# Output projection and gate stage: one tile's work emitted next to the following tile's, on two sets of buffers

**Profiler page.** How to read it: one execution, slowest core, us unless ns; L and a number is a source line. 1 busy time by engine, 2 the same in 40 slices (tenths; PEclk the granted TensorE clock), 3 DMA queues, 4 the chain that set the end, 5 groups by cost and what they waited for, 6 DMA issues and landing times.

```text
span 4933.3 us, 84056 instructions; the slowest of 8 cores (4907.3 to 4933.3 us)
## 1 busy us (share of the span) xinstructions
PE 3029.3 (61%) x18004; PEld 1516.5 (31%) x18004; DVE 1684.6 (34%) x5089; ACT 1377.4 (28%) x3064; POOL 258.3 (5%) x236
## 2 busy tenths in 40 slices
PE   2667765666665569744437667656666455696444
PEld 1333333333332324322123333333333223342221
DVE  2333332333324434322233333323333244342232
ACT  2323432344422222111124323423444122221111
POOL 0000000000000011110000000000000000111000
PEclk9666566755566669877765566575555666798777
DMA  2200000000020024400020000000000200344000
GB/s 87 20 10 1 10 1 15 3 4 4 4 19 3 3 24 39 64 5 1 1 36 1 10 10 1 1 15 6 4 4 1 18 3 3 30 40 62 22 22 26
DMA packets 168405, 77.60 MB, mean 16 GB/s; under 512 B 143895, under 2 KB 162021, under 8 KB 167909
## 3 DMA queue, kind: packets, MB, share of 16 engines
q0 software_dynamic: 157312, 49.16, 9.7%
q1 hardware_dynamic: 10597, 23.06, 1.5%
HBM read 112.95 MB, written 8.41 MB: 25 GB/s over the span
## 4 chain that ended last, share of the span: by engine, by line
PE 51%; DVE 18%; issue 12%; ACT 10%; DMA 4%; POOL 2%; DVEq 1%; ACTq 0%; SPq 0%; POOLq 0%
PE ps L217 39%; PE ps L216 10%; ACT arena L225 7%; DVE arena L243 7%; DVE arena L234 5%; DVE arena L231 3%; PE ps L221 3%; DMA arena<-w_in 3%; ACT arena L230 2%; POOL arena L234 2%; DVEq L115 1%; ACT arena L226 1%; DVE ps L247 1%; DVE arena L239 1%; DVE arena L238 1%
## 5 line engine op out<-in xcount | busy, mean ns | idle before, releaser
L217 PE MATMUL ps<-arena 128*128 128x512 bf16 (+12 forms) x11876 | 2430.5, 353 | 367.5 <-DMA arena<-w_in 161.0
L217 PEld LDWEIGHTS ps<-arena 128*128 128x128 bf16 (+5 forms) x11876 | 1072.6, 111 | 1234.8 <-issue 729.2
L216 PE MATMUL ps<-arena 128*128 128x65 bf16 (+1 forms) x4848 | 643.9, 265 | 585.5 <-ACT arena L225 534.8
L225 ACT ACTIVATE arena<-ps 128x512 bf16<-128x512 f32 (+5 forms) x896 | 499.6, 563 | 1157.5 <-PE ps L217 1085.0
L221 PE MATMUL ps<-arena 128*128 128x128 bf16 (+1 forms) x1280 | 199.1, 291 | 942.8 <-ACT arena L230 421.8
L216 PEld LDWEIGHTS ps<-arena 128*128 128x128 bf16 x4848 | 367.4, 120 | 1140.3 <-issue 1126.4
L243 DVE SCALAR_TENSOR_TENSOR arena<-ps,arena 128x256 f32<-128x256 f32 (+3 forms) x960 | 356.6, 384 | 983.4 <-PE ps L217 558.2
L243 DVE SCALAR_TENSOR_TENSOR arena<-arena,ps 128x512 f32<-128x512 f32 (+2 forms) x320 | 237.1, 741 | 931.8 <-PE ps L217 550.5
L225 ACT ACTIVATE arena<-arena 128x128 bf16<-128x128 f32 (+2 forms) x870 | 305.9, 355 | 775.5 <-DVE arena L243 576.4
L221 PEld LDWEIGHTS ps<-arena 128*128 128x128 bf16 (+1 forms) x1280 | 124.2, 136 | 1033.0 <-issue 1027.7
L230 ACT ACTIVATE arena<-ps 128x128 bf16<-128x128 bf16 (+6 forms) x496 | 176.1, 388 | 843.2 <-PE ps L221 421.9
(11 more groups left out here) (26 smaller groups left out, 352.8 us busy)
## 6 DMA issues: line engine op xcount, KB each, us to landing
arena<-w_in POOLq DMA_DIRECT2D x96, 256.0 KB, 4.4
arena<-x SPq DMA_DIRECT2D x16, 512.0 KB, 13.5
out<-arena SPq DMA_DIRECT2D x16, 512.0 KB, 2.6
arena<-w_out POOLq DMA_DIRECT2D x4, 1024.0 KB, 11.9
arena<-w_ple_gate POOLq DMA_DIRECT2D x4, 1024.0 KB, 18.7
arena<-scr SPq DMA_DIRECT2D x2, 1536.0 KB, 8.5
arena<-w_in POOLq DMA_DIRECT2D x16, 128.0 KB, 4.3
arena<-w_br_a POOLq DMA_DIRECT2D x16, 128.0 KB, 4.6
```

Source lines behind the costliest of these rows:

```text
L216: return S.add('pe', lambda h: h.matmul(out, lhsT, rhs, start=start, stop=stop, skip_group_check=True), reads, writes)
L217: return S.add('pe', lambda h: h.matmul(out, lhsT, rhs, start=start, stop=stop), reads, writes)
L225: return S.add('act', lambda h: h.activation(out=out, in_=in_, func=func, bias=bias, scale=scale), reads, writes)
```

**Timings so far.**

| what | value |
|---|---|
| time, median of 2 runs (lowest to highest) | 4981.77 us (4937.35 to 5026.2) |
| the profiled execution's own time, and its span | 4934.87 us, 4933.3 us |
| spans of the 8 cores | 4907.3 to 4933.3 us |
| mean granted TensorE clock by core | 0.672 to 0.674 of full speed |
| busy share of the span: PE, DVE, ACT, POOL | 61%, 34%, 28%, 5% |
| first and last residual add of the stage on GpSimd | starts at 2095.3 and 4912.8 us, 32 in all, 2337 ns each |

**Task.**

```python
for l in range(DEPTH):                     # DEPTH = 2
    ...                                    # three mixers, merged by gates
    x = x + rms_norm(y @ w_out[l], norm_post[l])
    x = x + jax.nn.sigmoid(x @ w_ple_gate[l]) * (p[l] @ w_ple_proj[l])
```

**Patch.** The body of the tile loop is split in two functions. `m2_stageA` holds the `w_out` matmuls, the norm, the residual add and the cast; `m2_stageB` holds the transposes, the gate and the projection. The loop adds `m2_stageA(t + 1)` ahead of `m2_stageB(t)`. Tile t uses PSUM banks 0 to 3 when t is even and 4 to 7 when it is odd; `t1`, the bf16 tile, `x1T` and the statistics columns exist twice, and the bf16 tile now lies in `hn`. Stage B handles its two halves of 512 columns one after the other: both gate halves go to the same bank, both projection halves to another, and tanh and the two elementwise operations are issued per half.

```diff
-        V2 = ps_t[:, 0:2, :].rearrange("p a b -> p (a b)")
-        G2 = ps_t[:, 2:4, :].rearrange("p a b -> p (a b)")
-        P2 = ps_t[:, 4:6, :].rearrange("p a b -> p (a b)")
-        for t in range(NT):
+        t1s = [t1, Tg]
+        Tgs = [f32(512), f32(512)]
+        t2s = [f32(512), f32(512)]
+        x1Ts = [x1T, b16(8, 128)]
+
+        def m2_stageA(t):
+            p = t % 2
+            vb = 4 * p
+            V2 = ps_t[:, vb:vb + 2, :].rearrange("p a b -> p (a b)")
             for half in range(2):
                 for kc in range(8):
                     lhs = y2buf[:, kc, t * 128:(t + 1) * 128] if kc < 7 else hT[:, 0, t * 128:(t + 1) * 128]
-                    mm(PS(half), lhs, wout[:, kc, half * 512:(half + 1) * 512], kc == 0, kc == 7, ['y2', 'wout'], [('ps', half)])
-            act(junk, V2, AF.Square, [('ps', 0), ('ps', 1), 'junk'], ['junk', 'stat'], accum=stat[:, 0:1])
-            rsqrt_newton(stat[:, 16:17], stat[:, 0:1], 1, 1.0 / D_, 4.0 * EPS, RK, stat[:, 64:66], stati)
-            stt(t1, V2, stat[:, 16:17], gpost, ALU.mult, ALU.mult, [('ps', 0), ('ps', 1), 'stat', 'gpost'], ['t1'])
-            tt('pool', xres[:, t, :], xres[:, t, :], t1, ALU.add, [('x', t), 't1'], [('x', t)])
-            cp('act', x1b, xres[:, t, :], [('x', t)], ['x1b'])
+                    mm(PS(vb + half), lhs, wout[:, kc, half * 512:(half + 1) * 512], kc == 0, kc == 7, ['y2', 'wout'],
+                       [('ps', vb + half)])
+            R = [('st2', p)]
+            act(junk, V2, AF.Square, [('ps', vb), ('ps', vb + 1), 'junk'], ['junk'] + R, accum=stat[:, p:p + 1])
+            rsqrt_newton(stat[:, 16 + p:17 + p], stat[:, p:p + 1], 1, 1.0 / D_, 4.0 * EPS, R, stat[:, 64 + 2 * p:66 + 2 * p],
+                         stati[:, p:p + 1])
+            stt(t1s[p], V2, stat[:, 16 + p:17 + p], gpost, ALU.mult, ALU.mult, [('ps', vb), ('ps', vb + 1), 'gpost'] + R, [('t1', p)])
+            tt('pool', xres[:, t, :], xres[:, t, :], t1s[p], ALU.add, [('x', t), ('t1', p)], [('x', t)])
+            cp('act', hn[p], xres[:, t, :], [('x', t)], [('hn', p)])
+
+        def m2_stageB(t):
+            p = t % 2
+            vb = 4 * p
+            gb = vb + 2
+            pbk = vb + 3
             for kc in range(8):
-                tr(PSB(6)[:, kc * 128:(kc + 1) * 128], x1b[:, kc * 128:(kc + 1) * 128], ['x1b', 'ident'], [('ps', 6)])
-            cp('dve', x1T, PSB(6).rearrange("p (a b) -> p a b", b=128), [('ps', 6)], ['x1T'])
+                tr(PSB(vb)[:, kc * 128:(kc + 1) * 128], hn[p][:, kc * 128:(kc + 1) * 128], [('hn', p), 'ident'], [('ps', vb)])
+            cp('dve', x1Ts[p], PSB(vb).rearrange("p (a b) -> p a b", b=128), [('ps', vb)], [('x1T', p)])
             for half in range(2):
                 for kc in range(8):
-                    mm(PS(2 + half), x1T[:, kc, :], wpg[:, kc, half * 512:(half + 1) * 512], kc == 0, kc == 7, ['x1T', 'wpg'], [('ps', 2 + half)])
+                    mm(PS(gb), x1Ts[p][:, kc, :], wpg[:, kc, half * 512:(half + 1) * 512], kc == 0, kc == 7, [('x1T', p), 'wpg'],
+                       [('ps', gb)])
                 for kc in range(2):
-                    mm(PS(4 + half), pTl[:, kc, t * 128:(t + 1) * 128], wpp[:, kc, half * 512:(half + 1) * 512], kc == 0, kc == 1,
-                       ['pTl', 'wpp'], [('ps', 4 + half)])
-            act(Tg, G2, AF.Tanh, [('ps', 2), ('ps', 3)], ['Tg'], scale=0.5)
-            stt(t1, Tg, 1.0, P2, ALU.add, ALU.mult, ['Tg', ('ps', 4), ('ps', 5)], ['t1'])
-            stt(xres[:, t, :], t1, 0.5, xres[:, t, :], ALU.mult, ALU.add, ['t1', ('x', t)], [('x', t)])
+                    mm(PS(pbk), pTl[:, kc, t * 128:(t + 1) * 128], wpp[:, kc, half * 512:(half + 1) * 512], kc == 0, kc == 1,
+                       ['pTl', 'wpp'], [('ps', pbk)])
+                act(Tgs[p], PS(gb), AF.Tanh, [('ps', gb)], [('Tg', p)], scale=0.5)
+                stt(t2s[p], Tgs[p], 1.0, PS(pbk), ALU.add, ALU.mult, [('Tg', p), ('ps', pbk)], [('t2', p)])
+                xs = xres[:, t, half * 512:(half + 1) * 512]
+                stt(xs, t2s[p], 0.5, xs, ALU.mult, ALU.add, [('t2', p), ('x', t)], [('x', t)])
             if l == nl - 1:
                 dma('sp', out_d.ap()[t * 128:(t + 1) * 128, :], xres[:, t, :], reads=[('x', t)], stream='out')
+
+        m2_stageA(0)
+        for t in range(NT):
+            if t + 1 < NT:
+                m2_stageA(t + 1)
+            m2_stageB(t)
         S.barrier()
         top[0] = mark_layer
 
```

**Forecast.** One closed chain of 24.0 us a tile was taken as the bound, no engine being full. A period of about 19.3 us saves 4.7 over some 15 tiles and two layers, 141 us: from 4935 to 4795 us, range 4740 to 4870.

**Outcome.** Change in run time: -3.0%.

| what | before | after |
|---|---|---|
| median time (lowest to highest) | 4936.87 us (4932.93 to 5026.2, 10 runs) | 4827.84 us (4769.91 to 4918.13, 11 runs) |
| ratio to before | | 0.970, 95% interval 0.967 to 0.974 |
| the profiled execution's own time, and its span | 4934.87 us, 4933.3 us | 4835.05 us, 4833.5 us |
| issue of layer two's `w_out` load to the end of the span | 4933.3 - 4521.0 = 412.3 us | 4833.5 - 4503.5 = 330.0 us |

The account below looks back on a forecast made before the run.

Parts of the forecast that it names:

- What leaves the loop: Changed stage's tile loop: GpSimd's add (2.35 us), cast (1.06 us) and transposes leave; 8.8 us remain from w_out matmuls through copy.
- VectorE's order keeps the Newton steps: VectorE's queue: x1T copy of tile t stands behind tile t+1's scaling, so 6.7 us up to the scaling stay.
- The cast doesn't hold up the tanh: ScalarE: the cast is over at 11.6 us after the w_out matmuls, so tanh no longer waits for it.
- the 8 matmuls of the first gate half at half clock: TensorE after its idle wait: 8 x 0.43 = 3.4 us, reaching 12.3 us after the w_out matmuls.
- mostly fast ones behind them: TensorE, 26 matmuls after the first gate half: 5.6 us at full clock, 11.2 at half; mostly fast ones expected.
- The rival: TensorE's clock stays at half throughout: period 13.0 + 11.2 = 24.2 us, kernel near 4940 us; chance of slower 0.04.
- The term that was mis-sized: Period of one tile in the changed stage: about 19.3 us, 4.7 less than 24.0.
- 0.6 us of waiting for tanh between the halves: Second gate half reuses the bank and waits for tanh: some 0.6 us, estimated from half the cast's 1.06, to 13.0.
- some 15 tiles a layer: Count multiplying the saving of 4.7 us a tile: some 15 tiles and two layers, 141 us.

**Why the prediction was right.**

Main cause: stage B of tile t now works on a cast that was ready before, so GpSimd's add, the cast and the transposes no longer stand between one tile's `w_out` matmuls and the next tile's. In layer one's stage the mean tile went from 23.7 to 18.8 us, and the kernel from 4936.87 to 4827.84 us. Of the parts of the change, the order and the second bf16 tile are both needed, and nothing else: with the order put back and all second buffers kept the kernel took 4940.26 us (ratio 0.997); with the order but a single bf16 tile, 4946.32 us (0.998), since the transposes then wait for the next tile's cast, which they also read, so that the second bf16 tile is needed for the right values too; with the order and a second bf16 tile alone 4776.63 us (0.967), as much as the whole change (0.970).

Point by point:

- **What leaves the loop.** The prediction took add, cast and transposes off the loop and kept the Newton steps, the scaling and the copy on it, 8.8 us from the end of the `w_out` matmuls to the copy's end. The trace shows 8.7 us (2255.63 to 2264.34), and 13.7 us became 8.85 us up to the first gate matmul. This is 4.9 of the 5.3 us that the tile gained (24.0 to 18.7).
- **VectorE's order keeps the Newton steps.** The prediction left them on the loop because VectorE's copy of tile t stands behind the scaling of tile t+1. With one Newton step in place of three, a tile took about 17 us in place of 18.8. With the copy and gate of tile t ahead of the next tile's Newton steps, a tile took 10.7 us and the kernel 4546.01 us (0.915). The Trainium skill, page "TensorE: Matmul & The Clock Gate", section "Architectural detail: the array is 16× 32×32, not 1× 128×128", says that VectorE and ScalarE take their queues strictly in order. The trace agrees: a copy whose transposes were over at 2256.07 started at 2263.65, right behind the scaling in front of it.
- **The cast doesn't hold up the tanh.** Both run on ScalarE, and the prediction had the cast over in time. True, but by little: the cast ended 0.45 us before the tanh began.
- **The clock.** The prediction took the 8 matmuls of the first gate half at half clock, 3.4 us, and mostly fast ones behind them. Measured in one tile: 3.27 us for 8 (0.41 each), 5.77 us for 26 (0.22 each). The granted clock of the stage rose from 0.73 to 0.77. The rival, a clock at half throughout and a kernel slower than before, did not come.
- **The term that was mis-sized.** The prediction added up 18.6 us a tile, with 0.6 us of waiting for tanh between the halves, and rounded up to 19.3 for slow matmuls behind that wait. A tile did not pay both in full. The tile from 2255.63 to 2274.35 paid the wait (TensorE idle for 0.41 us) and had no slow matmul behind it, and took 18.7 us. In the next one the first 10 matmuls and two behind them were slow, TensorE waited 0.2 us for the tanh by the starts of the matmuls, and the 36 took 10.42 us; the tile took 18.9 us. The mean was 18.8 us. The prediction also counted some 15 tiles a layer, 141 us in all, where the stage of 16 tiles saved 82.3 us in layer two, 165 us for two layers. The lowest times therefore lie near 4770 us and not at 4795. The median of 4827.84 us lies on the other side; what the profiled execution shows of that is its merge stage, at a granted clock of 0.81.
- **The wait for tanh between the halves.** Both halves of the gate go to one PSUM bank, so the second waits for the first one's tanh. This costs nothing that can be measured against work on whole rows: the 36 matmuls took 9.9 and 10.4 us in two tiles of the changed kernel, and 9.6 and 10.6 us in two tiles with the order and a second bf16 tile alone, on whole rows. Why it costs nothing wasn't tried.
- **What the prediction didn't see.** It gave the gain to stage B having a ready cast, and did not name the second bf16 tile as the condition for it. A later expectation, that the order would do with single buffers, failed on the same point (4946.32 us).

**What to carry to other kernels.**

Write down the loop from one tile's first matmul to the next tile's, in the order of each engine's queue, and ask for each operation whether it must stand there; a change of order pays by what leaves that loop, and here a second buffer paid only where the order would otherwise have made a reader wait for the next tile's writer. After such a change look at what is queued in front of the next consumer: here the copy that feeds TensorE stood behind a chain of small operations of another tile, and moving it ahead took the kernel from 4776.63 to 4546.01 us, more than the order and the second bf16 tile had gained together (0.915 against 0.967 of the time before).

**What the runs showed of the hardware that was not expected.**

**Waits have a price of their own.** Between the last Newton step (ends at 2261.03) and the scaling (2262.45) VectorE does nothing for 1.4 us in one tile of the changed kernel, and the chain of waits shows its sequencer passing one wait instruction after another, each 0.02 us and 0.05 us to the next:

```profile
2260.98 0.02 DVEq L115
2261.00 0.05 issue
```

The scaling waits for each of the 16 `w_out` matmuls by itself, and 16 steps of 0.07 us make 1.1 us, which is also the mean gap: 12.3 us over eleven tiles, in the idle column of this row of the changed kernel:

```profile
L243 DVE SCALAR_TENSOR_TENSOR arena<-ps,arena 128x1024 f32<-128x1024 f32 x11 | 14.1, 1283 | 12.3 <-issue 12.3
```

With the gate moved ahead of the Newton steps the copy comes first, its wait for the transposes covers the 16, and the gap is gone: the last step starts at 2223.82 and the scaling at 2224.09. That the waits make the gap is read from these rows; it wasn't tried by itself.

**An operation of VectorE grew beside GpSimd's add.** With the gate moved ahead, the last operation of a tile, with both inputs in SBUF, runs beside the add and takes 2269 ns; the same operation took 1226 ns with the order and the second bf16 tile alone. In one tile the add runs from 2225.52 to 2227.88 us and this operation from 2226.72 to 2228.96, so they share 1.2 us. The one in front of it, with one input in PSUM, runs beside the add too (2225.39 to 2226.61) and didn't change (means of 1218 and 1222 ns). With the gate moved ahead:

```profile
L243 DVE SCALAR_TENSOR_TENSOR arena<-arena 128x1024 f32<-128x1024 f32 x14 | 31.8, 2269 | 1.5
...
L243 DVE SCALAR_TENSOR_TENSOR arena<-arena,ps 128x1024 f32<-128x1024 f32 x14 | 17.1, 1218 | 0.2
```

With the order and the second bf16 tile alone:

```profile
L243 DVE SCALAR_TENSOR_TENSOR arena<-arena 128x1024 f32<-128x1024 f32 x8 | 9.8, 1226 | 0.8
L243 DVE SCALAR_TENSOR_TENSOR arena<-arena,ps 128x1024 f32<-128x1024 f32 x8 | 9.8, 1222 | 59.5 <-ACT arena L225 59.5
```

The Trainium skill, page "SBUF — State Buffer", section "Who interferes with whom", says that an instruction of VectorE with two SBUF inputs contends with one of GpSimd that reads SBUF, and that the ports they share are an exclusive lock, so that the order of issue decides who blocks. The trace agrees: the add came first, and the operation behind it took 2269 against 1226 ns, longer by 1.0 us, near the 1.2 us shared. In that kernel it lay off the loop: the chain of waits doesn't contain it.

**The clock was lower where TensorE paused.** With the gate moved ahead TensorE was busy in 80 of 100 us, with gaps of 1.4 us at most, and the granted clock stayed at 1.00; in the changed kernel, with gaps of 8.0 to 8.4 us in every tile, it was 0.77.
